# A decoder layer's start: the norm folded into one pass, and another order of TensorE's first work

**Profile.** The page is one execution under the profiler, slowest core; times in us unless marked ns, Lnnn a source line. Parts: engine busy times, 40 slices in busy tenths (PEclk is TensorE's granted clock), DMA queues, the critical chain, the costliest instruction groups (busy, mean ns, idle before and its releaser), DMA issues.

```text
span 984.0 us, 14388 instructions
## 1 busy us (share of the span) xinstructions
PE 962.9 (98%) x5144; PEld 781.3 (79%) x5144; DVE 490.2 (50%) x1106; ACT 393.9 (40%) x705; POOL 12.1 (1%) x31
## 2 busy tenths in 40 slices
PE   7999999999999999999999899999999999999996
PEld 6687888888878878888787798888888888888884
DVE  3445655726747357365574567545444454421214
ACT  6244444535344354443544356433333333312112
POOL 1000000000000000000000002000000000000000
PEclk9999999999999999999999999999999999999998
DMA  9765432333414434243332021432323323222212
GB/s 307 231 196 147 128 109 84 110 107 107 149 43 128 128 107 125 67 128 109 112 100 70 18 87 51 131 96 85 106 86 93 99 85 107 85 95 97 85 65 86
DMA packets 151533, 106.94 MB, mean 109 GB/s; under 512 B 3510, under 2 KB 138830, under 8 KB 151502
## 3 DMA queue, kind: packets, MB, share of 16 engines
q1 hardware_dynamic: 151296, 106.45, 35.6%
q10 hardware_dynamic: 206, 0.08, 0.0%
HBM read 104.42 MB, written 2.10 MB: 108 GB/s over the span
## 4 chain that ended last, share of the span: by engine, by line
PE 93%; DVE 3%; ACT 1%; SPq 1%; DMA 1%; issue 0%; POOL 0%; DVEq 0%; ACTq 0%
PE bank L615 13%; PE bank L617 13%; PE bank L616 13%; PE bank L823 8%; PE bank L822 8%; PE bank L824 8%; PE bank L848 4%; PE bank L847 4%; PE bank L846 4%; PE bank L702 3%; PE bank L678 3%; PE bank L642 1%; PE bank L635 1%; PE bank L657 1%; PE bank L711 1%; DMA raw<-in_attn_w_in 1%
## 5 line engine op out<-in xcount | busy, mean ns | idle before, releaser
L1147 DVE TENSOR_TENSOR wl<-raw,wh 128x1024 fp32r<-128x1024 f32 x144 | 176.1, 1224 | 306.1 <-ACT wh L904 305.4
L904 ACT ACTIVATE wh<-raw 128x1024 fp32r<-128x1024 f32 x144 | 152.5, 1060 | 207.2 <-PE bank L824 112.8
L615 PE MATMUL bank<-hh,wl 128*128 128x512 f32 x544 | 221.1, 406 | 0.0
L617 PE MATMUL bank<-hl,wh 128*128 128x512 f32 x544 | 215.2, 396 | 0.0
L616 PE MATMUL bank<-hh,wh 128*128 128x512 f32 x544 | 215.0, 395 | 0.0
L822 PE MATMUL bank<-fh,wl 128*128 128x512 f32 x336 | 132.9, 396 | 0.0
L823 PE MATMUL bank<-fh,wh 128*128 128x512 f32 x336 | 132.9, 395 | 0.0
L824 PE MATMUL bank<-fl,wh 128*128 128x512 f32 x336 | 132.9, 395 | 0.0
L615 PEld LDWEIGHTS bank<-hh,wl 128*128 128x128 f32 x544 | 102.5, 188 | 25.9 <-issue 3.5
L617 PEld LDWEIGHTS bank<-hl,wh 128*128 128x128 f32 x544 | 102.2, 188 | 24.6
L616 PEld LDWEIGHTS bank<-hh,wh 128*128 128x128 f32 x544 | 102.4, 188 | 21.7
(11 more groups left out here) (173 smaller groups left out, 1086.2 us busy)
## 6 DMA issues: line engine op xcount, KB each, us to landing
raw<-in_attn_w_in SPq DMA_DIRECT2D x72, 512.0 KB, 3.8
raw<-in_ffn_w_up SPq DMA_DIRECT2D x44, 512.0 KB, 3.8
ada_raw<-in_w_ada SPq DMA_DIRECT2D x16, 1024.0 KB, 5.9
raw<-in_ffn_w_down SPq DMA_DIRECT2D x22, 512.0 KB, 3.3
ada<-in_w_ada SPq DMA_DIRECT2D x16, 256.0 KB, 7.0
raw<-in_attn_w_out SPq DMA_DIRECT2D x8, 512.0 KB, 3.7
x_nat<-in_x SPq DMA_DIRECT2D x4, 512.0 KB, 5.1
x_nat<-in_w_ada SPq DMA_DIRECT2D x8, 256.0 KB, 6.0
```

The source lines that it names most:

```text
L615: nc.tensor.matmul(bank[:], wl[:, slot, t], xh[:, t], start=(t == 0), stop=False)
L617: last = nc.tensor.matmul(bank[:], wh[:, slot, t], xl[:, t], start=False, stop=(t == KT - 1))
L904: nc.scalar.activation(dst, src, ACT.Copy).then_inc(done, 1)
L1147: nc.vector.tensor_tensor(dst, src, high.bitcast(F32), ALU.subtract).then_inc(done, 1)
```

**Timings so far.**

- median of 3: 985.43 us (984.48 to 985.79)
- profiled execution, its own time: 985.79 us
- its span: 984.0 us
- TensorE matmul busy: 962.9 us (98%)
- VectorE busy: 490.2 us (50%)
- ScalarE busy: 393.9 us (40%)
- share of TensorE in the chain that ended last: 93%
- HBM, mean over the span: 108 GB/s

**Reference program.**

```python
def rms_norm(x, gain):
    xf = x.astype(jnp.float32)
    y = xf * lax.rsqrt(jnp.mean(xf * xf, axis=-1, keepdims=True) + EPS)
    return (y * gain.astype(jnp.float32)).astype(x.dtype)

def modulate(x, gain, shift, scale):
    return rms_norm(x, gain) * (1 + scale[:, None, :]) + shift[:, None, :]
...
    cond = jax.nn.silu(c)
        mod = cond @ w_ada[i] + b_ada[i]
        sh1, sc1, g1, sh2, sc2, g2 = jnp.split(mod, 6, axis=-1)
        h = modulate(x, norm_mix[i], sh1, sc1)
        y = dilated_mixture_attention(h, attn_w_in[j], attn_w_out[j])
        x = x + g1[:, None, :] * y
        h = modulate(x, norm_ffn[i], sh2, sc2)
        x = x + g2[:, None, :] * conv_ffn(h, ffn_w_up[i], ffn_conv_w[i], ffn_conv_b[i], ffn_w_down[i])
    return rms_norm(x, norm_final)
```

**Modification.**

`xs`, x times the reciprocal root in a tile of its own, goes. `start_norm(c)` makes `xn = xT * gain * spread1` of two tiles after their gains; ScalarE's `hh` reads `xn` and only adds the shift; VectorE's `hl` is `xn + shift - hh` in one instruction. On TensorE `start_modulation(0)` goes ahead of the product that makes `spread1`, the holds have other lengths and places, and highs, lows, modulations and columns have another order.

```diff
--- before.py
+++ after.py
@@ -140,7 +140,6 @@
         rows_a = tensor(scope_s, "rows_a", [ROWS_A, P])
         rows_b = tensor(scope_s, "rows_b", [ROWS_B, P])
         xn = tensor(scope_s, "xn", [P, 4, T])
-        xs = tensor(scope_s, "xs", [P, KT, T])
         cond_m = tensor(scope_s, "cond_m", [P, KT, COND])
         mod_rows = tensor(scope_s, "mod_rows", [P, 2, T])
         diag1 = tensor(scope_s, "diag1", [P, T])
@@ -193,7 +192,6 @@
         low_done = [sem("low_done0"), sem("low_done1")]
         shifted = sem("shifted")
         diag1_done, spread1_done = sem("diag1_done"), sem("spread1_done")
-        xs_done = sem("xs_done")
         diag_done, spread_done = sem("diag_done"), sem("spread_done")
         xn_done = sem("xn_done")
         hh_done, hl_done = sem("hh_done"), sem("hl_done")
@@ -523,7 +521,7 @@
                 for _ in range(n):
                     nc.tensor.transpose(banks[4][:, 0:P], ident[:], ident[:])
             pe.wait_ge(const_done, 6)
-            hold(44)
+            hold(16)
             nc.tensor.matmul(banks[4][:, 0:P], same[:], same[:], start=True, stop=True).then_inc(same_done, 1)
             for i in range(NT):
                 pe.wait_ge(x_in[i], 16)
@@ -580,31 +578,32 @@
                                                 stop=(t == KT - 1))
                         if t == KT - 1:
                             last.then_inc(strip_done, 1)
+            start_modulation(0)
             pe.wait_ge(diag1_done, NT)
             nc.tensor.matmul(spread1[:], ones[:], diag1[:], start=True, stop=True).then_inc(spread1_done, 1)
-            start_modulation(0)
             start_columns(0)
             pe.wait_ge(start_taken, KT + 2)
+            hold(20)
+            start_highs((0, 1), range(RING))
+            start_lows((0, 1), range(RING))
             hold(16)
-            start_highs((0, 1), range(RING))
             start_modulation(1)
-            start_lows((0, 1), range(RING))
             start_columns(1)
-            hold(16)
+            hold(20)
             start_highs((2, 3), range(RING))
             start_highs((0, 1), (RING,))
             start_lows((0, 1), (RING,))
+            start_lows((2, 3), range(RING))
             start_modulation(2)
             start_highs((2, 3), (RING,))
-            start_lows((2, 3), range(2))
+            start_lows((2, 3), (RING,))
             start_columns(2)
-            start_lows((2, 3), (2, 3))
-            hold(10)
+            start_highs((4, 5), range(2))
+            start_lows((4, 5), range(2))
             start_modulation(3)
-            start_highs((4, 5), range(2))
+            start_highs((4, 5), (2, 3))
             start_columns(3)
-            start_highs((4, 5), (2, 3))
-            start_lows((4, 5), range(FIRST))
+            start_lows((4, 5), (2, 3))
             for s in range(FIRST):
                 start_highs((6, 7), (s,))
                 start_lows((6, 7), (s,))
@@ -920,10 +919,8 @@
             def start_high(c):
 
                 for t in range(*ADA1[c]):
-                    act.wait_ge(mod_step, 2 * (c + 1))
-                    act.wait_ge(xs_done, t + 1)
-                    nc.scalar.activation(hh[:, t], xs[:, t], ACT.Identity, bias=mod[:, t:t + 1],
-                                         scale=gain[:, 0, t:t + 1]).then_inc(hh_done, 1)
+                    act.wait_ge(xn_done, t + 1)
+                    nc.scalar.activation(hh[:, t], xn[:, t % 4], ACT.Identity, bias=mod[:, t:t + 1]).then_inc(hh_done, 1)
 
             split_qkv(0, 0)
             copy_rows(0)
@@ -1164,37 +1161,36 @@
                                                cols_a[:, MOD + lo:MOD + hi], ALU.add, ALU.mult).then_inc(mod_step, 1)
                 dve.wait_ge(mod_step, 2 * (c + 1))
 
-            def start_norm(tiles):
-
-                dve.wait_ge(spread1_done, 1)
-                for t in tiles:
-                    dve.wait_ge(start_taken, t + 1)
-                    nc.vector.tensor_tensor(xs[:, t], xT[:, t], spread1[:], ALU.mult).then_inc(xs_done, 1)
-
-            def start_low(c):
-
+            def start_norm(c):
+
+                if c == 0:
+                    dve.wait_ge(spread1_done, 1)
                 for t in range(*ADA1[c]):
                     if t >= 4:
                         dve.wait_ge(hl_done, t - 3)
-                    nc.vector.tensor_scalar(xn[:, t % 4], xs[:, t], gain[:, 0, t:t + 1], mod[:, t:t + 1], ALU.mult, ALU.add
-                                            ).then_inc(xn_done, 1)
+                    nc.vector.scalar_tensor_tensor(xn[:, t % 4], xT[:, t], gain[:, 0, t:t + 1], spread1[:],
+                                                   ALU.mult, ALU.mult).then_inc(xn_done, 1)
+
+            def start_low(c):
+
                 for t in range(*ADA1[c]):
-                    dve.wait_ge(xn_done, t + 1)
                     dve.wait_ge(hh_done, t + 1)
-                    nc.vector.tensor_tensor(hl[:, t], xn[:, t % 4], hh[:, t].bitcast(F32), ALU.subtract).then_inc(hl_done, 1)
-
-            start_norm(range(4))
+                    nc.vector.scalar_tensor_tensor(hl[:, t], xn[:, t % 4], mod[:, t:t + 1], hh[:, t].bitcast(F32),
+                                                   ALU.add, ALU.subtract).then_inc(hl_done, 1)
+
             split_qkv(0, 0)
             start_gains(0)
+            start_norm(0)
             split_qkv(0, 1)
+            start_low(0)
             split_qkv(0, 2)
-            start_low(0)
-            start_norm(range(4, KT))
             start_gains(1)
+            start_norm(1)
             split_qkv(0, 3)
             start_low(1)
             for c in (2, 3):
                 start_gains(c)
+                start_norm(c)
                 start_low(c)
 
             def take_values(n, g, dst):
```

**Estimate beforehand.** The prediction took TensorE to bound the kernel; +4.3 us at the highs of tiles 2 and 3, -1.2 us for a hold, +1.9 and +1.0 us behind columns 2 and 3 made +6.0 us, so 991.4 us, range 987.8 to 995.5 us.

**After the run.** The edit cost 1.1% of the run time.

| | before | changed |
|---|---|---|
| median | 985.04 us (984.48 to 985.79) | 996.54 us (992.39 to 997.06) |
| ratio | | 1.0108, 95% interval 1.0085 to 1.0131 |
| profiled execution, its own time | 985.79 us | 992.32 us |
| its span | 984.0 us | 990.1 us |

The kernel became slower, by more than forecast. Eight executions of it were recorded. Three (992.32, 992.39, 993.68 us) have a mean granted clock of 0.995, five (996.33 to 997.09 us) one of 0.988.

What follows compares the result with a forecast made beforehand.

Steps and rivals of the forecast that it cites:

- the loss of the start comes through whole: Whatever the opening adds to TensorE's order before the regular projection at 59.18 us reaches the end almost whole.
- The forecast sum: In the start on TensorE: +4.3 us, -1.2 us, +1.9 us and +1.0 us, together +6.0 us.
- The stalls: Uncovered gains, norm and hh on TensorE: +1.9 us behind columns 2, +1.0 us behind columns 3 despite four lows.
- The wait of TensorE for the third weight strip's low part: Ended at 24.53 us before; ends about 1.2 us later, since norms and lows go ahead on VectorE.
- a VectorE pass ahead of `hh`: Between gains and ScalarE's hh: one added pass of 0.7 us, taken from a same-sized instruction of 749 ns.
- one more stretch at a low clock, behind the new stall of 2 us: A second low-clock stretch behind the new stall would cost about 2 us more; counted only in the range.
- the stretch at a clock of 0.59 behind the weight wait: Behind the 2 us weight wait on TensorE: the low granted clock of 0.59 stays as before.
- 4.3 us: Delay at the highs of tiles 2 and 3: 1.2 us wait, hold of 16 (1.94), row copy 0.7, longer hold 0.5.
- the dropped hold: In TensorE's start: the hold of 10 goes, which saves 1.2 us.
- The first hold: At the opening on TensorE: shortened from 44 to 16, it ended before x had landed, so gives nothing.

**Why the prediction was right in direction and too low in size.**

**The main cause: the new order of TensorE's work.** TensorE bounds the kernel, and behind the start it never caught up. With the new order alone the kernel took 991.63 us, 7.2 us more than the 984.47 us of the kernel before beside it; with the new data path alone 986.51 us, 2.0 us more. The whole change cost 11.5 us in the first measurement (996.54 against 985.04 us) and 8.6 us in a later one on another chip (992.84 against 984.21 us). The order costs in two ways. A hold of 16 useless transposes stands ahead of modulation 1, on which all later tiles wait: with these transposes moved into idle time, 1.8 us went there, and the kernel took 989.82 instead of 992.84 us. And behind columns 2 TensorE has nothing left but highs of the tiles whose gains were just started, so it stands idle for 1.99 us, and once more for 0.96 us behind the lows that follow columns 3 (with the new order alone 1.30 and 0.28 us).

**What was right.** That the loss of the start comes through whole: in the profiled execution the regular loop began 5.41 us later, a new wait of 0.60 us followed, and the span grew by 6.1 us. The forecast sum was 6.0 us. The stalls were forecast as 1.9 and 1.0 us and measured 1.99 and 0.96 us. The wait of TensorE for the third weight strip's low part was to end 1.2 us later and ended 1.35 us later (25.88 for 24.53 us). The forecast gave norms and lows ahead of it on VectorE as the reason; with the data path alone the delay was 1.19 us, but with the order alone it was 1.40 us too, so the later `spread1` was a second reason that it did not name. That a VectorE pass ahead of `hh` takes about 0.7 us holds: two such passes took 1.41 us, and without the pass each of the two stalls was 0.7 us shorter.

**The step that failed: the clock behind the new stalls.** The prediction said that one more stretch at a low clock, behind the new stall of 2 us, would cost about 2 us, and kept it out of the sum. In the trace of an execution of 995.87 us there are two such stretches. The granted clock is 0.54 from 48 to 53 us, right behind the 1.99 us stall, and this stretch costs 2.7 us; behind the 0.96 us stall, for which the prediction had no such term, it falls again (0.90 from 58 to 63 us, 0.83 from 63 to 70 us) and costs 1.3 us. So the term is 4.0 us, not 2. It was also the common case in the first measurement: five of eight executions, at 996.3 to 997.1 us and a mean clock of 0.988, among them three of the four whose median is 996.54 us. That lies above the upper bound of 995.5 us, while the three executions at 0.995 took 992.3 to 993.7 us. That the clock fell at these same two places in those five is inferred from the same mean clock and the same distance of 4 us; no trace of one was taken. When six more executions were taken on another chip it was two of six. With the hold moved, 13 of its transposes behind columns 2 and 3 behind the later lows (0.51 and 0.63 us of idle time left), the one traced execution has a clock of 1.00 in every window from 48 to 70 us, and six of six stayed at or below 991.22 us. That supports the account; against two of six it is no proof. The Trainium skill, in "TensorE: Matmul & The Clock Gate", section "Part 1: The HAM clock gate", says that the array's clock is either 1.2 or 2.4 GHz, by how busy TensorE has lately been. The trace agrees on the two levels, with matmuls 0.43 us apart at 25 to 28 us before the change and 0.23 us apart elsewhere.

**A step that was wrong but hidden.** The prediction let the stretch at a clock of 0.59 behind the weight wait (25 to 29 us before the change) stay. In the changed kernel's profile the same window is at 1.00. That is why the highs of tiles 2 and 3 began only 2.8 us late (36.77 for 33.96 us) and not 4.3 us. The row of the kernel before:

```profile
33.96 0.48 PE L571 MATMUL bank<-hh,wl 128*128 128x512 f32 x1
```

Of the 5.41 us, 2.8 less the 1.25 us of the dropped hold plus both stalls make 4.5 us; the other 0.9 us is not assigned to rows. So the forecast sum met the span partly by luck, by two misses that cancel: 1.5 us too much early, 0.9 + 0.6 us (the later wait) too little. The stretch at 0.59 was itself no fixed part of the kernel before. With the hold moved it was there again (0.60), with the first hold put back at 44 too (0.68), with either half of the change alone it was not (1.00). And 24 more executions of the kernel before took from 982.7 us at a mean clock of 0.998 to 986.3 us at 0.995; the profiled one, 985.79 us at 0.993, is one of the longer ones.

**The first hold.** Cutting it from 44 to 16 was said to give nothing. It leaves TensorE idle for 2.92 us before x, and the clock is 0.66 from 10 to 15 us; the 32 transposes of x take 5.35 instead of 4.03 us. Put back at 44, the hold did not remove the later falls of the clock (0.73 from 48 to 53 us). Its cost alone was not measured, because the kernel with it put back also took up the instruction traffic told below.

**What stays open.** Why the clock falls behind these stalls in some executions and not in others. On the traces the first stall is the same 1.99 us in both.

**What to carry to other kernels.**

When one engine bounds the kernel, write its order so that something independent stands behind every step whose answer has to travel through other engines; here the answer to columns 2 (gains, norm, `hh`) left 1.99 us of TensorE idle in the new order and none in the old one. Transposes that only fill belong into time that is idle anyway, in front of the late operand and not in front of the step that others wait for. And forecast each new stall on TensorE twice: once with its length, and once with the stretch at half clock that may follow, which here cost 2.7 us behind a stall of 1.99 us and 1.3 us behind one of 0.96 us.

**What the runs showed of the hardware that was not expected.**

- **The clock can fall in some executions and not in others behind the same stall.** The changed kernel took 992.32 us at a mean granted clock of 0.995 and 995.87 us at 0.988, with the same 1.99 and 0.96 us of idle time in the start. A stall near 560 us, which no edit touched, shows it more broadly: it is 2.52 to 2.56 us long in all eight profiles of this case, and the clock falls behind it in five and stays at 1.00 in three. With nearly the same times around it, the window from 556 to 561 us is at 0.66 in the kernel before and at 1.00 with the data path alone. From the end of this wait to the end of TensorE's next one it is 16.5 us (556.84 to 573.32) against 14.9 us (556.94 to 571.81), so this fall costs 1.6 us. The windows, first of the kernel before, then with the data path alone (TensorE busy, granted clock, DMA share, GB/s):

  ```profile
  556.00:561.00 5.00, 4.16 (x27) 0.66 0.01 3
  ...
  556.00:561.00 5.00, 4.06 (x45) 1.00 0.01 3
  ```

  One profile shows one of the two only, and two profiles of one kernel can differ by such a fall.
- **More instructions ahead of a loop can cost time inside it.** With 28 transposes added to the first hold (1005.69 us), or 18 added in idle places (995.92 us), the page shows 38 instruction packets on q8 instead of 20, and waits of up to 1.8 us inside the loop: two, of 3.6 us in all, with 18 added, and four, of 6.7 us in all, with 28 added. With the hold moved and the count kept there were 20 packets and no such wait. The changed kernel has 72 of these transposes and the kernel before 86, both with 20 packets; the two with 38 packets have 90 and 100. So a limit on the number is as possible as a matter of where the loop comes to lie, and nothing here tells them apart. The waits stand together with the packets; that one makes the other was not tested by itself. The Trainium skill, in "Runtime: NRT & Kernel Launch", section "Instruction fetch mechanics", says that a taken branch to a target outside the window of instructions held stops the engine until that target has been fetched. Waits inside a loop alone would fit that; no run here shows the branch itself.
